# The end of each expert stage: rows loaded on the scatters alone, norms by tile between the sums, first convolution weights into a freed expert slot

## The diff under test

- **Rows loaded on the scatters alone.** SP goes through its loop of further passes earlier and then waits for the scatters' own semaphores (`await_scatters`) instead of POOL's `all_passed`. Each of the ten row loads has a place of its own (`comb(t, k)`, in freed slots of the ring) and none waits for `combined`. POOL waits for the scatters behind its loop. The norm's gain is loaded ahead of SP's loop.
- **Norms by tile, between the sums.** DVE sums tile t+1 and then scales tile t. ACT squares tile t+1, then takes the root of tile t (`tail_square`, `tail_root`; the division and EPS are in the root's scale and bias). In stage 0 this takes in the prompt tiles alone, with their transposes (`norm1.turn`) and copies (`norm1.copies`), ahead of the barrier; the sample tile is summed, normed and turned in the convolution part, its transposes behind `glu(0)`.
- **First convolution weights into a freed expert slot.** `W1` is laid out in two halves. The first half goes into gate and up of slot 0 when expert 30's products with them are done; the second half, the state rows and the vectors are loaded behind the row loads. `W2` is loaded when the sample tile has been turned.

The core of the diff:

```diff
 class Norm:
+    def copies(self, act, t):
+        if t == TT:
...
+    def scale(self, dve, t):
+        r = rows(t)
+        if t >= self.kept:
+            dve.wait_ge(n_turned, self.at(2 * (t - self.kept + 1), HALVES))
+        if t == 0:
+            dve.wait_ge(n_gain_in, self.at(16, 16))
+        nc.vector.scalar_tensor_tensor(out=self.HN[0:r, t % self.kept, :], in0=X[0:r, t, :], scalar=SM[0:r, 32 + t:33 + t],
+                                       in1=self.G[0:r, :], op0=ALU.mult, op1=ALU.mult).then_inc(n_h_ready, 1)
+    def turn(self, pe, t):
+        pe.wait_ge(n_h_ready, self.at(t + 1, NT))
+        if t >= 2:
+            pe.wait_ge(n_copied, self.at(2 * (t - 1), HALVES))
...
+W1 = view(R, 0, 2, KT, 2 * HB)
+HN1 = view(R, KT * 2 * D, NT, D)
+GAIN = AR[:, 6 * D:7 * D]
+norm1 = Norm(1, A["norm_mix"][1], C["ht"], HN1, GAIN, 4)
+def comb(t, k):
+    at = KT * 2 * D + (NT + k) * D if t == TT else KT * 3 * D + (2 * t + k) * D
+    return view(R, at, D)
+def tail_square(act, squares, t):
+    r = rows(t)
+    nc.scalar.activation(HN1[0:r, t, :], X[0:r, t, :], ACT.Square, accum_out=SM[0:r, t:t + 1])
+    nc.scalar.activation(SM[:, 16 + t:17 + t], part[:, 0:1], ACT.Square).then_inc(squares, 1)
+def tail_root(act, squares, n, roots, t):
+    r = rows(t)
+    act.wait_ge(squares, n)
+    nc.scalar.activation(SM[0:r, 24 + t:25 + t], SM[0:r, t:t + 1], ACT.Sqrt, scale=1.0 / D, bias=SM[0:r, 200:201]).then_inc(roots, 1)
+def await_scatters(self, eng, before):
     for u in range(3):
-        pool.wait_ge(self.s[f"scattered{u}"], self.at(f"scattered{u}", 16 * GUESTS[u], before))
+        eng.wait_ge(self.s[f"scattered{u}"], self.at(f"scattered{u}", 16 * GUESTS[u], before))
 def moe_sp(sp, layer):
...
+    if final:
+        sp.dma_start(GAIN, A["norm_final"]...).then_inc(END["gain_in"], 16)
+    else:
+        norm1.sp(sp)
     more(sp, layer, again)
-    sp.wait_ge(RE["all_passed"], 1)
-    if final:
-        sp.dma_start(G_, A["norm_final"]...).then_inc(N4["gain_in"], 16)
+    if not final:
+        sp.wait_ge(main_pass.s["gate_done"], main_pass.at("gate_done", NE - 1, 0))
+        sp.wait_ge(main_pass.s["up_done"], main_pass.at("up_done", NE - 1, 0))
+        load_w1(sp, 0, w1a_in)
+    main_pass.await_scatters(sp, 0)
     for t in range(NT):
-        if t >= 3:
-            sp.wait_ge(RE["combined"], t - 2)
         for k in range(2):
             at = k * TOK + t * 128
-            sp.dma_start(Q["comb"][0:rows(t), 3 * k + t % 3, :], y_dram[at:at + rows(t), :]).then_inc(y_in[3 * k + t % 3], 16)
+            sp.dma_start(comb(t, k)[0:rows(t), :], y_dram[at:at + rows(t), :]).then_inc(samples_in if t == TT else y_in[t][k], 16)
...
+    else:
+        st_conv = A["state_conv"][0]
+        for j in range(2):
+            sp.dma_start(C["strows"][0:4 * ROW0, j, :], ...).then_inc(st_in, 16)
+        sp.wait_ge(RE["combined"], 1)
+        V_ = C["vrows"]
+        sp.dma_start(V_[0:CK, :], A["w_dw"][0]).then_inc(vec_in, 16)
...
+        load_w1(sp, 1, w1b_in)
 def moe_pool(pool, layer):
...
-    pool.sem_inc(RE["all_passed"], 1)
+    main_pass.await_scatters(pool, 0)
+    meet(pool)
 def moe_pe(pe, layer):
...
+    if not final:
+        for t in tiles:                    # range(NT if final else TT)
+            norm1.turn(pe, t)
 def moe_act(act, layer):
...
+    square(0)                              # waits for combined, then tail_square
+    for t in tiles:
+        if t + 1 in tiles:
+            square(t + 1)
+        tail_root(act, END["squares"], t + 1, END["roots"], t)
+        if not final and t >= 1:
+            norm1.copies(act, t - 1)
+    if not final:
+        norm1.copies(act, TT - 1)
 def moe_dve(dve, layer):
...
+    summed(0)                              # two sums of tile 0
+    for t in tiles:
+        if t + 1 in tiles:
+            summed(t + 1)
+        scaled(t)                          # waits for the root, reciprocal, scaling
 def conv_part():
     @block.sync
...
+        sp.wait_ge(n_turned, 2 * HALVES)
+        sp.dma_start(W2, A["w_pw2"][0].rearrange("(k p) n -> p k n", p=128)).then_inc(F["w2_in"], 16)
     @block.tensor
-        norm.pe(pe)
...
         glu(0)
+        pe.wait_ge(F["vec_copied"], 1)
+        norm1.turn(pe, TT)
     @block.scalar
-        norm.act(act, link)
-        norm.act_copies(act)
+        act.wait_ge(F["summed"], 1)
+        tail_square(act, F["squares"], TT)
+        tail_root(act, F["squares"], 1, F["roots"], TT)
     @block.vector
-        norm.dve(dve, link)
+        dve.wait_ge(samples_in, 32)
+        link(combine(dve, link, TT, 0))
+        combine(dve, link, TT, 1).then_inc(F["summed"], 1)
...
+        dve.wait_ge(F["roots"], 1)
+        link(V.reciprocal(SM[0:NS_, 32 + TT:33 + TT], SM[0:NS_, 24 + TT:25 + TT]))
+        norm1.scale(dve, TT)
```

## The computation

```python
x = x + mixer(rmsnorm(x, norm_mix[0]))
x = x + hier_moe(rmsnorm(x, norm_ffn[0]), ...)          # expert stage 0
x = x + conformer_conv(rmsnorm(x, norm_mix[1]), ...)    # convolution part
x = x + hier_moe(rmsnorm(x, norm_ffn[1]), ...)          # expert stage 1
return rmsnorm(x, norm_final)

def rmsnorm(x, g):
    return x * rsqrt(mean(x * x, axis=-1) + EPS) * g

def hier_moe(x):   # each token goes to 2 of 32 experts
    # group by argmax, top 2 of the 8 experts in it, softmax weights
    # expert: (silu(x @ w_eg[e]) * (x @ w_eu[e])) @ w_ed[e]
    # out[token] = sum over its two experts of weight * y
    ...

def conformer_conv(h):
    a, gate = split(h @ w_pw1 + b_pw1)      # (1024, 2048)
    y = causal_dwconv(a * sigmoid(gate), w_dw) + b_dw    # 31 taps
    return silu(layernorm(y)) @ w_pw2 + b_pw2
```

## Where the time went without the edit

| | us |
|---|---|
| median of 3 runs | 1869.09 (1864.49 to 1871.01) |
| the profiled execution's own time | 1871.93 |
| its span, first to last instruction | 1870.2 |
| TensorE busy | 1424.5 (76%) |
| DVE busy | 473.6 (25%) |
| ACT busy | 323.3 (17%) |
| POOL busy | 299.8 (16%) |
| mean granted TensorE clock | 0.894 |

### One profiled run, no edit

One profiled execution on the slowest core, in us unless ns is written; L12 is line 12 of the kernel. 1 busy time (PEld: TensorE's weight loads), 2 busy tenths in 40 slices (PEclk: granted clock), 3 DMA queues, 4 the chain that ended last, 5 costly groups with the idle time before them and its releaser, 6 DMA issues. The chain is left out here.

```text
span 1870.2 us, 20816 instructions
## 1 busy us (share of the span) xinstructions
PE 1424.5 (76%) x7932; PEld 780.5 (42%) x7932; DVE 473.6 (25%) x1019; ACT 323.3 (17%) x656; POOL 299.8 (16%) x394
## 2 busy tenths in 40 slices
PE   6999655599498777777771799878599877777770
PEld 3554233445254444444440443345355444444440
DVE  1013544532411000000003287822411100000014
ACT  3122221201111000000001143544111000000001
POOL 1000010100111111111110285700012111111110
PEclk9999655598699999999996799978699999999995
DMA  7600000113799999999994800410599999999984
GB/s 210 242 25 1 6 1 3 18 23 45 326 418 419 420 421 420 420 420 420 420 391 153 295 0 1 180 19 12 221 395 418 420 420 420 420 420 420 420 365 156
DMA packets 99025, 478.04 MB, mean 256 GB/s; under 512 B 25463, under 2 KB 28551, under 8 KB 49784
## 3 DMA queue, kind: packets, MB, share of 16 engines
q1 hardware_dynamic: 86040, 452.67, 59.8%
q0 software_dynamic: 12928, 24.62, 4.7%
HBM read 467.50 MB, written 28.27 MB: 265 GB/s over the span
## 5 line engine op out<-in xcount | busy, mean ns | idle before, releaser
L1312 PE MATMUL psum<-ring,arena 128*64 128x256 f32 x4096 | 470.4, 384 | 99.5 <-DMA ring<-in_w_expert_up 57.9
L1312 PEld LDWEIGHTS psum<-ring,arena 128*64 128x64 f32 x4096 | 293.3, 138 | 259.1 <-DMA ring<-in_w_expert_up 79.7
L1333 PE MATMUL psum<-ring,arena 128*64 128x512 f32 x1024 | 238.9, 608 | 77.3 <-issue 75.6
L1436 POOL COPY arena<-arena 128x1 int32 (+1 forms) x122 | 23.2, 190 | 854.2 <-DVE arena L1414 646.1
L1333 PEld LDWEIGHTS psum<-ring,arena 128*64 128x64 f32 x1024 | 79.7, 139 | 192.0 <-issue 188.4
L1414 DVE COPY arena<-psum 128x512 f32<-128x512 f32 x64 | 44.3, 692 | 325.9 <-PE psum L1333 325.9
L1889 PE MATMUL psum<-arena,ring 128*128 128x512 f32 x256 | 114.2, 605 | 8.7 <-DMA ring<-in_w_pw 8.7
L2122 DVE SCALAR_TENSOR_TENSOR psum<-arena,psum 128x512 f32<-128x512 f32 x136 | 102.8, 756 | 16.1 <-PE psum L1903 11.6
L1405 DVE TENSOR_TENSOR arena<-psum,arena 128x256 f32<-128x256 f32 x64 | 27.2, 425 | 306.2 <-ACT arena L1377 306.2
L1830 POOL TENSOR_TENSOR ring<-ring 128x512 f32<-128x512 f32 x72 | 91.6, 1273 | 39.3 <-ACT ring L2024 24.3
L1371 ACT ACTIVATE arena<-psum 128x512 f32<-128x512 f32 x64 | 38.2, 597 | 323.7 <-PE psum L1299 323.7
(11 more groups left out here) (398 smaller groups left out, 1270.0 us busy)
## 6 DMA issues: line engine op xcount, KB each, us to landing
ring<-in_w_expert_gate SPq DMA_DIRECT2D x64, 2048.0 KB, 34.2
ring<-in_w_expert_up SPq DMA_DIRECT2D x64, 2048.0 KB, 34.4
ring<-in_w_expert_down SPq DMA_DIRECT2D x64, 2048.0 KB, 34.5
arena<-y_rows SPq DMA_DIRECT2D x16, 512.0 KB, 6.4
ring<-in_w_pw SPq DMA_DIRECT2D x4, 2048.0 KB, 21.1
ring<-in_w_in_mix SPq DMA_DIRECT2D x3, 2048.0 KB, 20.4
ring<-in_w_out_mix SPq DMA_DIRECT2D x1, 4096.0 KB, 29.1
ring<-in_w_pw SPq DMA_DIRECT2D x1, 4096.0 KB, 25.8
```

Source lines behind the costliest of these rows:

```text
L1312: last = nc.tensor.matmul(P[q * CAP:(q + 1) * CAP, bank, 0:HF], Q["xt"][:, c, h, :], w[:, h, c, q * HF:(q + 1) * HF], start=(h == 0 and c ...
L1333: last = nc.tensor.matmul(P[q * CAP:(q + 1) * CAP, 4, :], Q["hidt"][:, c, h, :], ring(u)[2][:, h, c, q * HB:(q + 1) * HB], start=(h == 0 a ...
```

## Forecast, written ahead of the run

Queue hand-offs bound the expert stages' ends, a wait for weights the first convolution matmuls, then TensorE. Savings of 19.1 - 0.7 + 1.9 = 20.3 us take the median from 1869.09 to 1848.8; range 1843 to 1856.

## On the chip

Run time went down by 0.96%.

| | before | after |
|---|---|---|
| median, us | 1870.05 (1864.49 to 1872.29, 4 runs) | 1852.76 (1848.84 to 1855.07, 4 runs) |
| ratio after / before | | 0.9904, 95% interval 0.9875 to 0.9932 |
| the profiled execution's own time | 1871.93 | 1853.36 |
| its span | 1870.2 | 1851.6 |
| mean granted TensorE clock | 0.894 | 0.895 |

The kernel became 17.3 us faster by the medians, 18.6 by the two spans. 20.3 was forecast.

The account below looks back on a forecast made before the run.

Parts of the forecast that it names:

- The hand-off: End of each expert stage: row loads wait on POOL's loop; without it first sums come 6.2 and 7.9 us earlier.
- G: Start of the first convolution matmuls, 1046.97 before; forecast at 1027.8, 19.1 us earlier.
- the first line of the stretches: Start of the kernel to the last scatter's issue in stage 0; forecast difference 0.
- the last expert weights are in by about 972 + 0.72 x 8 = 977.8: First expert stage: a mean busy share of 0.72 from 972 to 980 puts the weights' landing long before the stage ends.
- they land at 979.1 + 10.6 = 989.7: First-half convolution weights, queued behind the last expert weights, land by 989.7 at 397 GB/s, far ahead of 1027.
- the rival of the late scatter: Stage 0: still-streaming convolution weights make the last scatter take 6.7 instead of 2.65, slipping 4.0 to 1852.8; chance 0.13.
- The rival by which the convolution weights hold up expert 31: Stage 0: shared engines stretch expert 31's weight stream by up to 10.6, to 1859.4; chance 0.05.
- The stretch from G to the second stage: Convolution start to stage 1's last scatter: the sample tile's eight transposes add 0.7 on TensorE.
- The POOL bound of 1.9: Convolution: POOL's bias sums come up to 1.9 late behind the sample's turn; nothing taken in the forecast.
- is spent again: Stage 1: of the 7.9 us gained at the first sum, the norms between sums use 6.0, leaving 1.9.
- Table loads: ACT's norms in both stages: one load per stage, 1.30 at the first root, without the skill page's extra drain.
- the rival of an earlier clock: Convolution start: TensorE already at 1.00 there, giving back 3 us, to 1845.8; chance 0.08.

Follow-up runs that it names:

- e1: Kernel before with one edit: SP's row loads wait on the scatters' own semaphores, not POOL's release; 1856.13 us, ratio 0.9932.
- e2: Changed kernel with the first half of the convolution weights loaded behind the barrier; 1867.91 us, ratio 0.9988.
- e7: Changed kernel measured again, with nothing altered; 1850.90 us, ratio 0.9900.
- e3: Changed kernel with the first-half convolution weights loaded behind the row loads and vectors, still ahead of the barrier; 1849.52 us, ratio 0.9897.
- e4: Changed kernel with ACT taking a tile's root right behind its own square; 1843.04 us, ratio 0.9847.
- e9: Like e8, but with no convolution weights ahead of the scatter, both first-half loads behind the row loads; 1834.33 us, ratio 0.9826.
- e8: Like e6, but with the 31 rows of taps loaded as 16 and 15 rows; 1834.37 us, ratio 0.9819.
- e5: Changed kernel with half the first-half weights and the vectors early, the rest behind row loads, state rows and second half behind the barrier; 1850.33 us, ratio 0.9895.
- e6: Changed kernel with the edits of e4 and e5 together; 1839.92 us, ratio 0.9837.

## Looking back

### Why the prediction was right, and where it was off

**The gain is of the three named mechanisms, and its size came out inside the range.** The hand-off went: e1 alone gives 0.68%. The weights ahead of the barrier went where they were said to: without them G is 13.9 later (e2), and in the changed kernel nothing waits for them. The norm left the series: from the first sum to G it is 27.45 where 1027.8 - 999.8 = 28.0 was forecast, and 41.00 before. No run has the early weights with the old norm, so what the norm alone brings in stage 0 is read from these stretches. The three do not add up one by one: by the medians the other two bring only 3.4 us beyond e1 (5.2 by e7), and the intervals of e1 and the changed kernel overlap, since the late scatter, the norms in stage 1 and the longer stretch behind G take most of it back. There is luck in the total, too: 1.8 of the 18.6 between the two profiles lies in the first line of the stretches, which is no effect of the change.

**The step that failed** is "the last expert weights are in by about 972 + 0.72 x 8 = 977.8", and with it "they land at 979.1 + 10.6 = 989.7". A mean share over eight microseconds says how many bytes moved, not when the last engine is through; the last expert weights are in only at 987.9 in the kernel before, and the convolution weights behind them still run at 997.5. This puts the rival of the late scatter in the forecast's place: 5.79 to the row load instead of 2.77, a loss of 3.0 where the rival had 4.0. e2 and e3 (2.84, 2.83 with no stream) show the cause. The rival's 1852.8 is the time that was measured, but partly by luck, since two other terms were off. The rival by which the convolution weights hold up expert 31 did not come: from its first product with the gate weights to its scatter's issue it is 991.75 - 971.02 = 20.73 us, and was 993.53 - 972.85 = 20.68.

**The stretch from G to the second stage was mis-sized:** +3.15 against +0.7. Of it 0.5 is the sample tile's turn. Another part is TensorE at its lower level for longer, behind an idle wait of the same length. The changed kernel's wait and its clock around it, the clock of the kernel before (its wait ends at 1151.58), and e3:

```profile
1133.57 1.12 PE L1975 MATMUL psum<-keep,ring 128*128 128x128 f32 x4 [3.05 <-ACT ring L2100]
```

```profile
1132.00:1142.00 10.00, 8.43 (x16) 4.12 (x17) 5.00 (x7) 6.94 (x12) 6.34 (x5) 0.66 0.00 1
```

```profile
1150.00:1160.00 10.00, 8.42 (x19) 4.12 (x20) 5.42 (x8) 6.96 (x11) 6.35 (x5) 0.83 0.00 1
```

```profile
1131.86 0.65 PE L1972 MATMUL psum<-keep,ring 128*128 128x128 f32 x4 [3.04 <-ACT ring L2097]
```

```profile
1130.00:1140.00 10.00, 8.14 (x22) 3.91 (x23) 7.01 (x11) 7.21 (x12) 6.10 (x5) 1.00 0.00 1
```

A mean of 0.66 over ten microseconds is 6.8 at 0.50 (1.2 GHz), one of 0.83 is 3.4; e3, which runs the same code behind the barrier, stays at 1.00 (2.4 GHz). From the end of the wait to the matmuls that turn the convolution's state for its output (L1944 before, L2004 now), the changed kernel takes 52.70, the kernel before 52.14 and e3 50.45. So the longer time at the lower level costs about 0.6 of the 3.15. A third part comes right behind. Before, then the changed kernel:

```profile
1203.72 0.28 PE L1944 MATMUL psum<-keep,arena 128*30 128x128 f32 x1 [1.72 <-DVE arena L2140]
...
1205.48 6.25 PE L1953 MATMUL psum<-ring,keep 128*128 128x512 f32 x14
```

```profile
1186.27 0.28 PE L2004 MATMUL psum<-keep,arena 128*30 128x128 f32 x1 [0.96 <-DVE arena L2207]
...
1189.05 6.28 PE L2013 MATMUL psum<-ring,keep 128*128 128x512 f32 x14 [0.86 <-DVE ring L2211]
```

TensorE now waits 0.86 for DVE where it did not wait, and these matmuls start 2.78 behind the first row instead of 1.76: 1.0 more. The last 1.1 lies behind them, and no single cause was found for it; that rest of the stretch is between 623.8 and 626.2 in all eleven profiles, and shortest before. The longer stretch came back in three profiles with the whole first half issued early (785.43, 786.76, 786.78) and in none of the others (782.02 to 784.18), and so did both the 6.8 at the lower level and the wait for DVE. So they go with that arrangement, but why the clock falls for longer and why DVE is late in it stays open; no run here separates it. The POOL bound of 1.9 was not the cause: POOL's bias sums came 0.55 later, with no wait of another engine behind them.

**The second stage** came out better than forecast by 0.8, since one tile takes 5.49 instead of 5.79, and by 0.5 in its stores. The forecast's point that most of the earlier start "is spent again" holds: e1, with the old norm, ends 34.61 behind the scatter, the changed kernel 37.72 (34.50 + 3.22). The norms by tile cost this stage 3.1 in the order in which ACT ran them; with the root first (e4) they gain.

**Table loads:** one in each stage, as taken. The load starts 0.01 behind the filler (1007.50 + 0.19) and the root 0.02 behind the load; the drain of 1.38 that the Trainium skill adds ("ScalarE: Activation LUTs", section "What ACT_TABLE_LOAD costs") is not there, so the row's 1.30 was the right term.

**The clock at G** is 0.50, as forecast; the rival of an earlier clock did not come in the changed kernel. It came in part in e9, for one, whose clock is 1.00 from 1017 to 1020: the vectors' matmuls take 0.66 instead of 1.04 there, and the first 32 of the convolution 15.67 instead of 16.68.

### What to carry to other kernels

Before a transfer is put behind a stream and ahead of something latency-bound, look at the stream's tail window by window, not at its mean share: one late engine of 16 was enough to hold a scatter here, and a small transfer whose rows all go to one engine, as the 31 rows did, makes such an engine. When an engine alternates between two tiles, put the operation that another engine waits for ahead of the one that nobody waits for yet; here it was worth 9.7 us by the medians, where the whole change brought 17.3. An engine that issues transfers and also stands in a barrier delays the barrier by the time that its issues take, so what is not needed before it goes behind it.

### What I had not expected of the hardware

- The tail of a weight stream is uneven over the DMA engines: shares of 0.58, 0.38, 0.22, 0.12 over ten microseconds before it ends.
- A queue on one engine (0.06 of 16) raised the scatter's time to the next load from 2.7 to 6.0, as much as the whole stream did (5.8).
- SP's issue of two 2 MB loads took 15.67 behind the expert weights and 12.50 behind the row loads in the changed kernel, and 4.87 in e9; the 4 MB of `W2`, issued at 1045.75 when the DMA share was 0.00, took 0.37.
- Around an idle wait of TensorE of 3.05, kernels with the same instructions there spent 0 (e3, e8, e9), 3.4 (before, e1, e2, e5, e6) and 6.8 us (changed, e4, e7) at the lower clock level.
